# The samples' down product on two halves of TensorE's columns

## The chip, the cores and the metric

One Trainium2 chip, all 8 cores, each with the same program on its own data: one prompt sequence of 2048 tokens and 16 of the 128 running sequences (4 new tokens each, so 64 rows of samples). The metric is the device time of the slowest core, in microseconds.

## The reference

One layer of a hybrid decoder. For each row: a normed input product, a gated short convolution beside a retention with 8 heads, an output product added to the input (this sum is called x1 here), and then the part that the change touches:

```python
xn = _rmsnorm(x, norm2_g)
x = x + (jax.nn.silu(xn @ w_gate) * (xn @ w_up)) @ w_down
...
y_prompt = _rmsnorm(xp, final_norm_g)[:, N_META:]
y_sample = _rmsnorm(xs, final_norm_g)
```

D_MODEL is 1024 and the hidden width 2816 = 22 x 128. `w_down` turns 2816 hidden values of a row into 1024 output values. `_rmsnorm` divides a row by the root of its mean square (with 1e-6 added) and multiplies it by a gain per column. Inputs and outputs are f32; the products take bf16 operands.

## The kernel before

The program is written out by hand, one list of instructions for each engine, ordered among the engines by semaphores alone. Its stages are: norm and transposes of 18 tiles of rows, the convolution's products, the retention and the output product tile by tile, then the gate and up products (`gate_up`, lines 882 and 886) that fill HT, the hidden values, with hidden features on the partitions, and last the down product. x1 of each tile is stored in the output tensor (`yp` or `ys`) and read back in the last stage.

The last stage, the only one that changes, goes over 17 tiles in the order `DOWN` = 1 to 17. Tiles 1 to 16 are 128 rows of the prompt, tile 17 is the 64 rows of samples (`SAMPLE`; its index is `ZJ` = 16). For each tile:

- TensorE (line 927): with a tile's rows of HT as weights, WD is streamed, 22 products that accumulate for each part of the 1024 output columns. `dn_parts` gives the parts and the PSUM banks: 512 and 512 columns for a whole tile; 512, 256 and 256 for the samples, in three banks. The samples' weights are 128x64, on the lower 64 of the array's columns.
- VectorE (line 1344): adds each part to x1 in one of the four row buffers of X.
- ScalarE (line 1074): squares the row of 1024 columns and a constant column (1024 x 1e-6 as its square), and sums them.
- GpSimd (line 651): the sum to the power -1/2.
- VectorE (line 1358): row times that scalar times the gains (`gf`, which were multiplied by 32 once).
- SyncE: stores the tile (line 446; the last four at line 453) and loads x1 for the tile four later (line 383) when the store has landed.

For the samples, the last tile, the steps are cut differently. VectorE adds three parts, and multiplies the second half of the columns with the gains into `zg` (line 1349) as they come. ScalarE squares 768 columns (line 1082) and then 257 (line 1085); VectorE adds the two sums (line 1353); GpSimd takes the power; then VectorE scales the first half of the columns (line 1358) and ScalarE the second, from `zg` (line 1090), and each half is stored through its own queue (SyncE's line 453, ScalarE's line 1092). The buffer of `zg` lies in the space of the gate and up weights, as the change's new buffers do.

The change also uses a property of the layout: a product whose output lies in PSUM partitions 64 to 127 and has 64 columns of weights stands on the upper half of the array's columns. In the kernel before, none does.

Further lines that the prediction names: the score products (line 783) run on half of the array's rows each, once on the lower and once on the upper 64; line 771 is four whole-array transposes; the queries against the samples' states (line 732) are 64 products with 64-column weights and 64 columns streamed; line 1334 is the scaling of the gains.

Of the kernel before, what the change touches and what calls it, by code (L numbers as in the profile page):

```python
# [9 lines left out]
ALU = mybir.AluOpType  # L10
# [60 lines left out]
def rows(t):  # L71
    return 16 if t == 0 else (64 if t == SAMPLE else 128)
# [6 lines left out]
def mcol(t):  # L79
    return 128 * (t - 1)  # L80
# [53 lines left out]
def tile_item(t):  # L134
# [4 lines left out]

ENGINE_SEMS = (  # L140
    "pe_tr1", "pe_h", "pe_c", "pe_b", "pe_q", "pe_k", "pe_v", "pe_g", "pe_qtr", "pe_ktr", "pe_sc", "pe_pv", "pe_kv",
    "pe_rotr", "pe_skv", "pe_wo0", "pe_wo1", "pe_tr2", "pe_gate", "pe_up", "pe_dn0", "pe_dn1", "pe_dn2",
    "act_sq1", "act_xs1", "act_hsb", "act_cacc", "act_csq", "act_Sbf", "act_sg", "act_QK", "act_mixt",
    "act_sq2", "act_xs2", "act_silu", "act_ysq", "act_zsq", "act_zo",
    "dve_id", "dve_par", "dve_eps", "dve_gf", "dve_xs1", "dve_xt1", "dve_u", "dve_c1", "dve_c2", "dve_mix", "dve_rq", "dve_rk", "dve_v",
    "dve_gs", "dve_c", "dve_gr", "dve_ro", "dve_sa", "dve_pt", "dve_xa0", "dve_xa1", "dve_xt2",
    "dve_qtm", "dve_s0t", "dve_ht", "dve_xd0", "dve_xd1", "dve_xd2", "dve_zg", "dve_zs", "dve_yo",
    "pool_head", "pool_r1", "pool_car", "pool_q", "pool_k", "pool_S", "pool_gn", "pool_cg",
    "pool_r2", "pool_qtm", "pool_km", "pool_So", "pool_rf",
)  # L150
# [4 lines left out]
    "o_x0", "o_x1", "o_x2", "o_x3", "o_y0", "o_y1", "o_y2", "o_y3", "o_yz", "o_nrs0", "o_nrs1", "o_nc", "o_nrp",  # L155
)


# [53 lines left out]
def build_nc():  # L212
    nc = bass.Bass("TRN2", target_bir_lowering=False)

    def din(name, shape):
        return nc.dram_tensor(name, list(shape), F32, kind="ExternalInput").ap()

    def dout(name, shape):
        return nc.dram_tensor(name, list(shape), F32, kind="ExternalOutput").ap()
# [143 lines left out]
    with contextlib.ExitStack() as st:  # L363
# [6 lines left out]
        def x1_stored(w, j):  # L370

            w.wait_ge("o_x%d" % ((L_RES + j - 1) % 4), 16 * ((j - 1) // 4 + 1))

        def y_stored(w, j):

            w.wait_ge("o_y%d" % ((L_FIN + j) % 4), 16 * (j // 4 + 1))


        def sync_prog(e):
# [55 lines left out]
            w.wait_ge("pe_tr2", 17)  # L435
            e.dma_start(out=gf[:, :], in_=nf.partition_broadcast(128)).then_inc(S["d_gf"], 16)
            w.wait_ge("act_xs2", 17)
            for j, t in enumerate(DOWN):
                L = L_FIN + j
                x1_stored(w, ORDER.index(t))  # L440
                if j < 4:
                    for jj in range(14, 18):
                        x1_stored(w, jj)
                else:
# [5 lines left out]
            for j in range(len(DOWN) - 4, len(DOWN)):  # L450
                ncol = D if j < ZJ else 512
                w.wait_ge("dve_yo", j + 1)
                e.dma_start(out=y_rows(DOWN[j])[:, 0:ncol], in_=X[:rows(DOWN[j]), (L_FIN + j) % 4, 0:ncol]).then_inc(
                    S["o_y%d" % ((L_FIN + j) % 4)], 16)
            w.wait_ge("o_yz", 16)
            for j in range(len(DOWN) - 4, len(DOWN)):
                y_stored(w, j)
            w.wait_ge("o_nrs0", 16 * 4)
            w.wait_ge("o_nrs1", 16 * 4)
            w.wait_ge("o_nc", 16)  # L460
# [3 lines left out]
        def pool_prog(e):  # L464
# [180 lines left out]
            for j, t in enumerate(DOWN):  # L645
                n = rows(t)
                if j < ZJ:
                    w.wait_ge("act_ysq", j + 1)
                else:
                    w.wait_ge("dve_zs", 1)  # L650
                e.tensor_tensor(out=stat[:n, t, 5:6], in0=stat[:n, t, 4:5], in1=neghalf[:n, 0:1],  # L651
                                op=ALU.pow).then_inc(S["pool_rf"], 1)


        def pe_prog(e):
# [259 lines left out]
            for j, t in enumerate(DOWN):  # L915
                n = rows(t)
                w.wait_ge("dve_ht", tile_item(t))
                w.wait_ge("d_wd", 16 * 11)
                for q, (bk, o0, o1) in enumerate(dn_parts(j)):
                    if j < 4:  # L920
                        w.wait_ge("dve_ht", max(k for k in range(NGU) if bk in gu_banks(k)) + 1)
                    elif q < 2:
                        w.wait_ge("dve_xd%d" % q, j - 3)
                    else:
                        w.wait_ge("dve_xd0", j - 2)
                    for f in range(NFF):
                        ins = e.matmul(PB[bk][:n, 0:o1 - o0], lhsT=HT[:, f, mcol(t):mcol(t) + n],  # L927
                                       rhs=WD[:, f, o0:o1], start=(f == 0), stop=(f == NFF - 1))
                    ins.then_inc(S["pe_dn%d" % q], 1)


        def act_prog(e):
# [136 lines left out]
            for j, t in enumerate(DOWN[:ZJ]):  # L1069
# [7 lines left out]
            t = DOWN[ZJ]  # L1077
            n = rows(t)
            xz = X[:n, (L_FIN + ZJ) % 4, :]
            w.wait_ge("dve_xd1", ZJ + 1)  # L1080
            w.wait_ge("act_ysq", ZJ)
            e.activation(out=junk[:n, 0:768], in_=xz[:, 0:768], func=AF.Square,
                         accum_out=stat[:n, t, 6:7]).then_inc(S["act_zsq"], 1)
            w.wait_ge("dve_xd2", 1)
            e.activation(out=junk[:n, 768:D + 1], in_=xz[:, 768:D + 1], func=AF.Square,
                         accum_out=stat[:n, t, 7:8]).then_inc(S["act_zsq"], 1)
            w.wait_ge("dve_zg", 2)
            w.wait_ge("pool_rf", ZJ + 1)
            w.wait_ge("act_zsq", 2)
            e.activation(out=xz[:, 512:D], in_=zg[:n, :], func=AF.Copy, scale=stat[:n, t, 5:6]).then_inc(S["act_zo"], 1)  # L1090
            w.wait_ge("act_zo", 1)
            e.dma_start(out=y_rows(t)[:, 512:D], in_=xz[:, 512:D]).then_inc(S["o_yz"], 16)


        def dve_prog(e):
# [235 lines left out]
            for k in range(7, NGU):  # L1331
# [4 lines left out]
            for j, t in enumerate(DOWN):  # L1336
                n = rows(t)
                L = L_FIN + j
                ncol = D if j < ZJ else 512
                for q, (bk, o0, o1) in enumerate(dn_parts(j)):  # L1340
                    w.wait_ge("pe_dn%d" % q, j + 1 if q < 2 else 1)
                    x_loaded(w, L)
                    xr = X[:n, L % 4, o0:o1]
                    e.tensor_tensor(out=xr, in0=xr, in1=PB[bk][:n, 0:o1 - o0],  # L1344
                                    op=ALU.add).then_inc(S["dve_xd%d" % q], 1)
                    if j == ZJ and q:
                        w.wait_ge("dve_xd%d" % q, j + 1 if q < 2 else 1)
                        w.wait_ge("dve_gf", 1)
                        e.tensor_tensor(out=zg[:n, o0 - 512:o1 - 512], in0=xr, in1=gf[:n, o0:o1],
                                        op=ALU.mult).then_inc(S["dve_zg"], 1)  # L1350
                if j == ZJ:
                    w.wait_ge("act_zsq", 2)
                    e.tensor_tensor(out=stat[:n, t, 4:5], in0=stat[:n, t, 6:7], in1=stat[:n, t, 7:8],
                                    op=ALU.add).then_inc(S["dve_zs"], 1)
# [63 lines left out]
```

## Time and profile before

| | us |
|---|---|
| median of 3 runs | 851.82 |
| lowest, highest | 849.38, 929.92 |
| profiled execution | 851.17 |
| its span, slowest core (4) | 849.6 |
| spans of the 8 cores | 843.1 to 849.6 |
| TensorE busy | 803.5 (95%) |
| VectorE busy | 370.0 (44%) |
| ScalarE busy | 240.7 (28%) |
| GpSimd busy | 193.8 (23%) |

The profile is of one execution, on its slowest core; times within it are from the span's start. The execution's own time (851.17) holds some 1.6 us beside the span. A row of a timeline gives start and length in microseconds, the engine (PE is TensorE's products, PEld its weight loads, DVE VectorE, ACT ScalarE, POOL GpSimd; SPq and ACTq are queues that issue DMAs), line, operation, tensors and shapes; in brackets stands how long the engine had been idle before, and whose signal ended that. For TensorE `128*64` is the part of the array (rows by columns) that the instruction uses, and what follows is the shape streamed or loaded. A few records of products are missing from the trace (605 of 616 in one group), while weight loads are complete there.

### The profile page before, as it was taken

How to read it: one execution, taken by the hardware profiler on the slowest of the kernel's cores; microseconds unless marked ns; L12 is line 12 of the kernel's file. 1: busy time of each engine (PE TensorE's matmuls, PEld its weight loads, DVE VectorE, ACT ScalarE, POOL GpSimd, SP SyncE). 2: the span in 40 equal slices, each digit the busy share in tenths (PEclk: the TensorE clock that was granted, in tenths of full speed). 3: DMA queues.
4: the chain of work that ended last, by engine and by line, in shares of the span. 5: the costliest groups of instructions: out<-in, count | busy, mean ns of one | idle time of the engine just before them, and what ended most of it. 6: DMA issues, size and time to landing. Idle time of an engine off the chain costs nothing.

```text
span 849.6 us, 13713 instructions; the slowest of 8 cores (843.1 to 849.6 us)
## 1 busy us (share of the span) xinstructions
PE 803.5 (95%) x4904; PEld 427.7 (50%) x4958; DVE 370.0 (44%) x573; ACT 240.7 (28%) x448; POOL 193.8 (23%) x232
## 2 busy tenths in 40 slices
PE   2799997999989999899999999999999999999996
PEld 1664444555555455455555555555555544444444
DVE  2576666777858787642212122121221222322232
ACT  2376422345433444432111111111111101111111
POOL 2131014445565868420000000000000000000000
PEclk9899999999999999999999999999999999999999
DMA  7979906122112553217252525231211012233211
GB/s 156 206 213 197 200 1 127 42 84 74 67 72 76 134 161 116 88 50 192 51 100 50 100 51 95 55 75 25 51 25 26 1 49 100 100 124 124 99 62 62
DMA packets 23218, 78.25 MB, mean 92 GB/s; under 512 B 2656, under 2 KB 4448, under 8 KB 22384
## 3 DMA queue, kind: packets, MB, share of 16 engines
q0 software_dynamic: 7664, 27.92, 19.1%
q1 hardware_dynamic: 15120, 49.24, 16.6%
q8 instruction: 41, 0.67, 0.3%
q10 hardware_dynamic: 368, 0.21, 0.1%
q14 instruction: 25, 0.20, 0.1%
HBM read 85.68 MB, written 19.60 MB: 124 GB/s over the span
## 4 chain that ended last, share of the span: by engine, by line
PE 83%; POOL 5%; issue 5%; DVE 3%; DMA 3%; ACT 0%; POOLq 0%; DVEq 0%; SPq 0%; ACTq 0%
PE pb L927 19%; PE pb L882 19%; PE pb L886 19%; PE pb L675 10%; PE pb L684 9%; PE pb L793 3%; DMA sb_X<-xp 3%; POOL sb_ht L589 2%; POOL sb_wd L583 1%; PE pb L667 1%; POOL sb_gst L575 1%; DVE sb_wd L1119 1%; PE pb L802 0%; DVE sb_X L1249 0%; POOL sb_wd L561 0%
## 5 line engine op out<-in xcount | busy, mean ns | idle before, releaser
L882 PE MATMUL pb<-sb_xt,sb_gu 128*128 128x422 bf16 (+1 forms) x880 | 176.9, 344 | 1.8 <-DVE sb_wd L1300 1.8
L886 PE MATMUL pb<-sb_xt,sb_gu 128*128 128x422 bf16 (+1 forms) x880 | 175.5, 342 | 0.0
L1308 DVE TENSOR_TENSOR sb_ht<-pb,sb_sgate 128x422 bf16<-128x422 f32 (+1 forms) x110 | 65.9, 599 | 249.2 <-PE pb L886 249.2
L927 PE MATMUL pb<-sb_wd,sb_ht 128*128 128x512 bf16 (+2 forms) x755 | 160.8, 373 | 0.8
L1049 ACT ACTIVATE sb_sgate<-pb 128x422 f32<-128x422 f32 (+1 forms) x110 | 57.5, 523 | 247.5 <-PE pb L882 247.4
L684 PE MATMUL pb<-sb_ht,sb_xt 128*128 128x512 bf16 (+2 forms) x544 | 125.9, 382 | 1.4 <-issue 0.3
L882 PEld LDWEIGHTS pb<-sb_xt,sb_gu 128*128 128x128 bf16 x880 | 85.6, 97 | 74.2 <-issue 3.1
L886 PEld LDWEIGHTS pb<-sb_xt,sb_gu 128*128 128x128 bf16 x880 | 85.5, 97 | 72.4 <-issue 0.4
L927 PEld LDWEIGHTS pb<-sb_wd,sb_ht 128*128 128x128 bf16 (+1 forms) x770 | 76.1, 99 | 85.7 <-issue 0.4
L675 PE MATMUL pb<-sb_xt,sb_wd 128*128 128x512 bf16 (+2 forms) x567 | 91.6, 320 | 3.7 <-DVE sb_xt L1109 3.1
L684 PEld LDWEIGHTS pb<-sb_ht,sb_xt 128*128 128x128 bf16 (+2 forms) x560 | 53.8, 99 | 59.9 <-issue 2.5
L675 PEld LDWEIGHTS pb<-sb_xt,sb_wd 128*128 128x128 bf16 x576 | 50.6, 101 | 40.1 <-issue 4.0
L468 POOL DMA_DIRECT2D sb_gu<-gub x22 | 11.8, 539 | 240.8 <-PE pb L886 240.7
L793 PE MATMUL pb<-sb_ht 128*128 128x512 bf16 (+1 forms) x258 | 61.6, 380 | 0.8 <-issue 0.2
L1344 DVE TENSOR_TENSOR sb_X<-sb_X,pb 128x512 f32<-128x512 f32 (+2 forms) x35 | 23.5, 673 | 81.6 <-PE pb L927 81.6
L1074 ACT ACTIVATE sb_sgate<-sb_X 128x1025 bf16<-128x1025 f32 x16 | 17.0, 1062 | 136.4 <-DVE sb_X L1344 136.4
L651 POOL TENSOR_TENSOR sb_stat<-sb_stat,sb_neghalf 128x1 f32<-128x1 f32 (+1 forms) x17 | 9.2, 541 | 196.4 <-ACT sb_sgate L1074 188.0
L793 PEld LDWEIGHTS pb<-sb_ht 128*128 128x128 bf16 (+1 forms) x272 | 24.8, 99 | 26.2
L1358 DVE SCALAR_TENSOR_TENSOR sb_X<-sb_X,sb_stat,sb_xs 128x1024 f32<-128x1024 f32 (+1 forms) x17 | 21.3, 1253 | 35.3 <-POOL sb_stat L651 35.3
L489 POOL TENSOR_TENSOR sb_wd<-sb_wd 128x512 bf16<-128x512 f32 x16 | 20.3, 1268 | 64.6 <-DVE sb_wd L1119 64.6
L993 ACT ACTIVATE sb_xs<-sb_X,sb_stat 128x1024 bf16<-128x1024 f32 (+1 forms) x17 | 19.5, 1149 | 47.8 <-POOL sb_stat L569 47.8
L1117 DVE TENSOR_TENSOR sb_wd<-pb,sb_wd 128x512 f32<-128x512 f32 (+2 forms) x35 | 24.0, 686 | 15.1 <-PE pb L684 15.0
(111 smaller groups left out, 700.6 us busy)
## 6 DMA issues: line engine op xcount, KB each, us to landing
sb_X<-xp SPq DMA_DIRECT2D x32, 512.0 KB, 5.7
yp<-sb_X SPq DMA_DIRECT2D x32, 512.0 KB, 2.7
sb_gu<-gub POOLq DMA_DIRECT2D x22, 512.0 KB, 5.4
sb_X<-yp SPq DMA_DIRECT2D x16, 512.0 KB, 3.3
sb_wd<-wdb POOLq DMA_DIRECT2D x11, 512.0 KB, 7.4
sb_ht<-wretb POOLq DMA_DIRECT2D x4, 1024.0 KB, 22.3
sb_wd<-cwb POOLq DMA_DIRECT2D x3, 768.0 KB, 10.8
sb_wd<-srT SPq DMA_DIRECT2D x8, 256.0 KB, 3.1
```

The lines of the kernel that those rows point to most:

```text
L489: e.tensor_tensor(out=qrot[:n, :], in0=t1[:n, 0, :], in1=t2[:n, 0, :], op=ALU.add).then_inc(S["pool_q"], 1)
L675: ins = e.matmul(PB[bk][:, m0:m0 + c1 - c0], lhsT=CW[:, cc, br, kc, :], rhs=XT[:, kc, c0:c1], start=(kc == 0), stop=(kc == 7))
L684: ins = e.matmul(PB[bank][:n, :], lhsT=XT[:, kc, xcol(t):xcol(t) + n], rhs=WRET[:, kc, blk * 512:(blk + 1) * 512], start=(kc == 0), stop=( ...
L793: ins = e.matmul(PB[cb][:n, :], lhsT=MIXT[:, kc, mcol(t):mcol(t) + n], rhs=WOUT[:, kc, cb * 512:(cb + 1) * 512], start=(kc == 0), stop=(kc ...
L882: ins = e.matmul(PB[bg][:, :c1 - c0], lhsT=GU[:, f % 3, kc, 0:128], rhs=XT[:, kc, 16 + c0:16 + c1], start=(kc == 0), stop=(kc == 7))
L886: ins = e.matmul(PB[bu][:, :c1 - c0], lhsT=GU[:, f % 3, kc, 128:256], rhs=XT[:, kc, 16 + c0:16 + c1], start=(kc == 0), stop=(kc == 7))
L927: ins = e.matmul(PB[bk][:n, 0:o1 - o0], lhsT=HT[:, f, mcol(t):mcol(t) + n], rhs=WD[:, f, o0:o1], start=(f == 0), stop=(f == NFF - 1))
L1049: e.activation(out=sgate[:, k % 2, :c1 - c0], in_=PB[gu_banks(k)[0]][:, :c1 - c0], func=AF.Silu).then_inc(S["act_silu"], 1)
L1117: e.tensor_tensor(out=t1[:n, r, :].rearrange("p (h t d) -> p h t d", h=8, t=2), in0=p4, in1=cs_t[:n, t, 0:1, :].unsqueeze(1).to_broadcast( ...
L1308: e.tensor_tensor(out=HT[:, f, c0:c1], in0=PB[gu_banks(k)[1]][:, :c1 - c0], in1=sgate[:, k % 2, :c1 - c0], op=ALU.mult).then_inc(S["dve_ht ...
L1344: e.tensor_tensor(out=xr, in0=xr, in1=PB[bk][:n, 0:o1 - o0], op=ALU.add).then_inc(S["dve_xd%d" % q], 1)
L1358: e.scalar_tensor_tensor(out=X[:n, L % 4, 0:ncol], in0=X[:n, L % 4, 0:ncol], scalar=stat[:n, t, 5:6], in1=gf[:n, 0:ncol], op0=ALU.mult, op ...
```

## The change

The samples' tile leaves the common loop. Its two halves of 512 output columns go to the two halves of the array's columns: for each of the 22 hidden blocks one product writes columns 0 to 511 of the output into PSUM partitions 0 to 63, and the next writes columns 512 to 1023 into partitions 64 to 127 of the same bank. The result is a 128x512 tile, two partitions for a row. Its x1 is loaded in that shape (XZ), the gains too (gz). One addition, one square and one scaling take the place of those cut by columns. A row's sum of squares then lies on two partitions, 64 apart; a small f32 product with a constant matrix (`pairs`, a 2x2 tiling of the identity of 64) adds them and puts the sum on both. VectorE copies it out of PSUM, GpSimd takes the power on 128 partitions, and the two halves are stored through the same two queues. The constant column holds half of its square on each partition. The loads of XZ, gz and pairs are issued by SyncE at tile 5's turn, ahead of tile 1's store, behind a wait for the last gate/up product. The new code, cut to its core:

```diff
@@ SyncE
-            for j, t in enumerate(DOWN):
+            for j, t in enumerate(DOWN[:ZJ]):
...
+                if j == 4:
+                    x1_stored(w, SIDX)
+                    w.wait_ge("pe_up", NGU)
+                    for cb in range(2):
+                        e.dma_start(out=XZ[64 * cb:64 * cb + 64, 0:512], in_=ys[:, 512 * cb:512 * cb + 512]).then_inc(
+                            S["d_xz"], 16)
+                        e.dma_start(out=gz[64 * cb:64 * cb + 64, :],
+                                    in_=nf[512 * cb:512 * cb + 512].partition_broadcast(64)).then_inc(S["d_gz"], 16)
+                    e.dma_start(out=pairs[:, :], in_=pairs_d).then_inc(S["d_pairs"], 16)
+                if j >= 4:
                     w.wait_ge("dve_yo", j - 3)
...
+            w.wait_ge("dve_zo", 1)
+            e.dma_start(out=ys[:, 0:512], in_=XZ[0:64, 0:512]).then_inc(S["o_z0"], 16)
@@ TensorE
+            (bz, bs) = dn_banks(ZJ)
+            w.wait_ge("dve_xd0", ZJ - 3)
+            for f in range(NFF):
+                for cb in range(2):
+                    ins = e.matmul(PB[bz][64 * cb:64 * cb + 64, :], lhsT=HT[:, f, mcol(SAMPLE):mcol(SAMPLE) + 64],
+                                   rhs=WD[:, f, cb * 512:(cb + 1) * 512], start=(f == 0), stop=(f == NFF - 1),
+                                   skip_group_check=True)
+            ins.then_inc(S["pe_dz"], 1)
+            w.wait_ge("d_pairs", 16)
+            w.wait_ge("act_zsq", 1)
+            w.wait_ge("dve_xd1", ZJ - 3)
+            e.matmul(PB[bs][:, 0:1], lhsT=pairs[:, :], rhs=stat[:, SAMPLE, 6:7], start=True, stop=True).then_inc(
+                S["pe_zs"], 1)
@@ ScalarE
-            w.wait_ge("dve_xd1", ZJ + 1)
...
+            w.wait_ge("dve_ze", 1)
+            w.wait_ge("dve_zx", 1)
             w.wait_ge("act_ysq", ZJ)
+            e.activation(out=junk[:, 0:513], in_=XZ[:, 0:513], func=AF.Square,
+                         accum_out=stat[:, SAMPLE, 6:7]).then_inc(S["act_zsq"], 1)
+            w.wait_ge("dve_zo", 1)
+            e.dma_start(out=ys[:, 512:D], in_=XZ[64:128, 0:512]).then_inc(S["o_z1"], 16)
@@ VectorE
+                if j == 1:
+                    w.wait_ge("pe_up", NGU)
+                    e.memset(XZ[:, 512:513], (D * EPS / 2) ** 0.5).then_inc(S["dve_ze"], 1)
...
+            w.wait_ge("pe_dz", 1)
+            w.wait_ge("d_xz", 32)
+            e.tensor_tensor(out=XZ[:, 0:512], in0=XZ[:, 0:512], in1=PB[bz][:, :], op=ALU.add).then_inc(S["dve_zx"], 1)
+            w.wait_ge("dve_zx", 1)
+            w.wait_ge("d_gz", 32)
+            e.scalar_tensor_tensor(out=zg[:, :], in0=XZ[:, 0:512], scalar=32.0, in1=gz[:, :], op0=ALU.mult,
+                                   op1=ALU.mult).then_inc(S["dve_zg"], 1)
+            w.wait_ge("pe_zs", 1)
+            e.tensor_copy(out=stat[:, SAMPLE, 4:5], in_=PB[bs][:, 0:1]).then_inc(S["dve_zs"], 1)
+            w.wait_ge("dve_zg", 1)
+            w.wait_ge("act_zsq", 1)
+            w.wait_ge("pool_rf", ZJ + 1)
+            e.tensor_scalar(out=XZ[:, 0:512], in0=zg[:, :], scalar1=stat[:, SAMPLE, 5:6], scalar2=None,
+                            op0=ALU.mult).then_inc(S["dve_zo"], 1)
```

## Rows read from the trace of the kernel before

**Rows 1.** The spans and granted clocks of the cores; from the page, busy time by engine.

```profile
core 4: 849.6 us, clock 0.988
...
PE 803.5 (95%) x4904; PEld 427.7 (50%) x4958; DVE 370.0 (44%) x573; ACT 240.7 (28%) x448; POOL 193.8 (23%) x232
```

**Rows 2.** The chain of waits from 800 us on: start, length, what.

```profile
832.51 10.49 PE pb L927 x69
...
843.61 0.52 ACT sb_sgate L1085 x2
...
844.22 0.16 DVE sb_stat L1353
```

**Rows 3.** Groups by line and shape, 700 to 850 us: count, busy, mean.

```profile
L927 PE MATMUL pb<-sb_wd,sb_ht 128*128 128x512 bf16 x605 | 132.9, 379 | 0.7
L927 PEld LDWEIGHTS pb<-sb_wd,sb_ht 128*128 128x128 bf16 x616 | 60.3, 98 | 72.7
...
L927 PEld LDWEIGHTS pb<-sb_wd,sb_ht 128*64 128x64 bf16 x66 | 7.1, 110 | 2.8 <-issue 0.4
```

**Rows 4.** Order of time, 815 to 850 us: start, length, engine, what.

```profile
833.25 9.47 PEld L927 LDWEIGHTS pb<-sb_wd,sb_ht 128*64 128x64 bf16 x66 [0.42 <-issue]
833.43 0.69 DVE L1344 TENSOR_TENSOR sb_X<-sb_X,pb 128x512 f32<-128x512 f32 x1 [3.99 <-PE pb L927]
...
836.27 1.28 DVE L1358 SCALAR_TENSOR_TENSOR sb_X<-sb_X,sb_stat,sb_xs 128x1024 f32<-128x1024 f32 x1 [2.15 <-POOL sb_stat L651]
838.37 0.68 DVE L1344 TENSOR_TENSOR sb_X<-sb_X,pb 64x512 f32<-64x512 f32 x1 [0.81 <-PE pb L927]
...
843.10 0.41 DVE L1344 TENSOR_TENSOR sb_X<-sb_X,pb 64x256 f32<-64x256 f32 x1 [1.47 <-PE pb L927]
...
844.52 0.54 POOL L651 TENSOR_TENSOR sb_stat<-sb_stat,sb_neghalf 64x1 f32<-64x1 f32 x1 [8.42 <-DVE sb_stat L1353]
845.16 0.74 DVE L1358 SCALAR_TENSOR_TENSOR sb_X<-sb_X,sb_stat,sb_xs 64x512 f32<-64x512 f32 x1 [0.78 <-POOL sb_stat L651]
...
845.97 0.50 SPq L453 DMA_DIRECT2D ys<-sb_X  x1
```

**Rows 5.** The last stage: busy by engine, then granted clock, DMA share, GB/s.

```profile
681.00:846.00 165.00, 161.21 (x758) 76.06 (x770) 47.02 (x57) 20.57 (x37) 9.20 (x17) 1.00 0.24 91
```

**Rows 6.** Order of time on TensorE: loads at 243, scores at 266, transposes at 278.

```profile
243.17 1.81 PEld L732 LDWEIGHTS pb<-sb_gu,sb_ht 128*64 128x64 bf16 x32
...
266.35 0.41 PE L783 MATMUL pb<-sb_wd 64*128 64x128 bf16 x8
...
278.49 0.39 PE L771 MATMUL pb<-sb_ident,sb_wd 128*128 128x128 bf16 x4
```

**Rows 7.** Groups by line and shape, whole span.

```profile
L783 PE MATMUL pb<-sb_wd 64*128 64x128 bf16 x128 | 6.5, 218 | 2.9 <-ACT sb_wd L1036 2.8
...
L771 PE MATMUL pb<-sb_ident,sb_wd 128*128 128x128 bf16 x64 | 6.2, 219 | 0.1
L1082 ACT ACTIVATE sb_sgate<-sb_X 64x768 bf16<-64x768 f32 x1 | 0.8, 842 | 5.8 <-DVE sb_X L1344 5.8
L1085 ACT ACTIVATE sb_sgate<-sb_X 64x257 bf16<-64x257 f32 x1 | 0.4, 422 | 1.4 <-DVE sb_X L1344 1.4
L667 PE MATMUL pb<-sb_ident,sb_xs 16*128 16x16 bf16 x8 | 0.4, 169 | 9.3 <-DVE sb_xs L1102 9.3
L1334 DVE TENSOR_SCALAR sb_xs<-sb_xs 128x1024 f32<-128x1024 f32 x1 | 0.7, 683 | 0.0
```

**Rows 8.** DMA issues (KB each, us to landing), and one row of SyncE's queue.

```profile
yp<-sb_X SPq DMA_DIRECT2D x32, 512.0 KB, 2.7
...
ys<-sb_X ACTq DMA_DIRECT2D x1, 128.0 KB, 2.9
...
sb_xs<-nf SPq DMA_DIRECT2D x1, 512.0 KB, 5.6
...
695.29 0.34 SPq L446 DMA_DIRECT2D yp<-sb_X  x1
```

More of the change, by code:

```diff
@@ L154 @@
     "d_gu0", "d_gu1", "d_gu2", "d_wd", "d_gf",
-    "o_x0", "o_x1", "o_x2", "o_x3", "o_y0", "o_y1", "o_y2", "o_y3", "o_yz", "o_nrs0", "o_nrs1", "o_nc", "o_nrp",
+    "o_x0", "o_x1", "o_x2", "o_x3", "o_y0", "o_y1", "o_y2", "o_y3", "d_xz", "d_gz", "d_pairs", "o_z0", "o_z1", "o_nrs0", "o_nrs1", "o_nc", "o_nrp",
 )
@@ L230, in build_nc @@
     smP_d = din("smP", [128, 512])
+    pairs_d = din("pairs", [128, 128])
     yp = dout("yp", [SEQ, D]); ys = dout("ys", [64, D]); nrpT = dout("nrpT", [128, 256])
@@ L311, in build_nc @@
     R4.back()
+    XZ = R4.f32(514)
+    gz = R4.f32(512)
     zg = R4.f32(512)
+    pairs = R4.f32(128)
     R4.back()
@@ L449, in sync_prog @@
                 load_x(L, y_rows(t), rows(t))
-            for j in range(len(DOWN) - 4, len(DOWN)):
-                ncol = D if j < ZJ else 512
+            for j in range(ZJ - 4, ZJ):
                 w.wait_ge("dve_yo", j + 1)
-                e.dma_start(out=y_rows(DOWN[j])[:, 0:ncol], in_=X[:rows(DOWN[j]), (L_FIN + j) % 4, 0:ncol]).then_inc(
+                e.dma_start(out=y_rows(DOWN[j]), in_=X[:rows(DOWN[j]), (L_FIN + j) % 4, 0:D]).then_inc(
                     S["o_y%d" % ((L_FIN + j) % 4)], 16)
-            w.wait_ge("o_yz", 16)
-            for j in range(len(DOWN) - 4, len(DOWN)):
+            w.wait_ge("dve_zo", 1)
+            e.dma_start(out=ys[:, 0:512], in_=XZ[0:64, 0:512]).then_inc(S["o_z0"], 16)
+            for j in range(ZJ - 4, ZJ):
                 y_stored(w, j)
+            w.wait_ge("o_z0", 16)
+            w.wait_ge("o_z1", 16)
             w.wait_ge("o_nrs0", 16 * 4)
@@ L649, in pool_prog @@
                 else:
+                    n = 128
                     w.wait_ge("dve_zs", 1)
@@ L918, in pe_prog @@
                 w.wait_ge("d_wd", 16 * 11)
-                for q, (bk, o0, o1) in enumerate(dn_parts(j)):
+                if j == ZJ:
+                    break
+                for cb, bk in enumerate(dn_banks(j)):
                     if j < 4:
                         w.wait_ge("dve_ht", max(k for k in range(NGU) if bk in gu_banks(k)) + 1)
-                    elif q < 2:
-                        w.wait_ge("dve_xd%d" % q, j - 3)
                     else:
-                        w.wait_ge("dve_xd0", j - 2)
+                        w.wait_ge("dve_xd%d" % cb, j - 3)
                     for f in range(NFF):
-                        ins = e.matmul(PB[bk][:n, 0:o1 - o0], lhsT=HT[:, f, mcol(t):mcol(t) + n],
-                                       rhs=WD[:, f, o0:o1], start=(f == 0), stop=(f == NFF - 1))
-                    ins.then_inc(S["pe_dn%d" % q], 1)
+                        ins = e.matmul(PB[bk][:n, :], lhsT=HT[:, f, mcol(t):mcol(t) + n],
+                                       rhs=WD[:, f, cb * 512:(cb + 1) * 512], start=(f == 0), stop=(f == NFF - 1))
+                    ins.then_inc(S["pe_dn%d" % cb], 1)
+            (bz, bs) = dn_banks(ZJ)
[11 more added lines that the diff above has]
+                S["pe_zs"], 1)
         def act_prog(e):
@@ L1335, in dve_prog @@
                             op0=ALU.mult).then_inc(S["dve_gf"], 1)
-            for j, t in enumerate(DOWN):
+            for j, t in enumerate(DOWN[:ZJ]):
                 n = rows(t)
                 L = L_FIN + j
-                ncol = D if j < ZJ else 512
-                for q, (bk, o0, o1) in enumerate(dn_parts(j)):
-                    w.wait_ge("pe_dn%d" % q, j + 1 if q < 2 else 1)
-                    x_loaded(w, L)
[L1343 to L1354, printed above, removed]
+                if j == 1:
+                    w.wait_ge("pe_up", NGU)
+                    e.memset(XZ[:, 512:513], (D * EPS / 2) ** 0.5).then_inc(S["dve_ze"], 1)
+                for cb in range(2):
+                    w.wait_ge("pe_dn%d" % cb, j + 1)
+                    x_loaded(w, L)
+                    xr = X[:n, L % 4, cb * 512:(cb + 1) * 512]
+                    e.tensor_tensor(out=xr, in0=xr, in1=PB[dn_banks(j)[cb]][:n, :],
+                                    op=ALU.add).then_inc(S["dve_xd%d" % cb], 1)
                 w.wait_ge("pool_rf", j + 1)
@@ L1390 @@
         "cwb": cwb, "wretb": wretb, "woutb": woutb, "gub": gub, "wdb": wdb,
-        "cs": cs, "tabs": tabs, "identf": identf, "smP": smP,
+        "cs": cs, "tabs": tabs, "identf": identf, "smP": smP, "pairs": c(np.tile(np.eye(64, dtype=np.float32), (2, 2))),
     }
```

31 lines of the change are left out of this document (6 added, 25 removed).

## The prediction

> **What bounds the kernel now.** I first read the spans and clocks of the cores. The slowest core, 4, spans 849.6 us of the profiled execution's 851.17 us [rows 1]; every core runs this same program, so what shortens its end shortens all eight. That execution stands 0.65 us below the median shown (851.82) and 1.8 above the lowest run (849.38). The sum is made against 851.17.
>
> Next the busy shares: TensorE is busy 95% of the span [rows 1]. Then the chain of waits at the end [rows 2]: TensorE runs without a break until 843.0 us, and behind it stands a tail of small steps, each waiting for the one before: addition, square, sum, power, scaling, store. So two things set the end: how long the last product (the samples' tile) takes, and how long the tail behind it is. The change touches only these.
>
> Then the end in order of time, and groups by shape. The 14 whole tiles of the last stretch take 132.9 us for the 616 products that their 616 weight loads stand for, 216 ns each [rows 3]. The samples' tile has 64 rows and costs as much: its first weight load is at 833.25, the addition behind its 22 products of 512 columns starts at 838.37, and the one behind its 44 products of 256 columns at 843.10 [rows 3, 4]. These 44 take 4.73 us, 107.5 ns each, half of 216: time follows the columns streamed, and half of the array's columns is idle. The granted clock is 1.00 (2.4 GHz) from 681 to 846 [rows 5].
>
> **The change, part by part.**
>
> *The product.* 22 of 512 and 44 of 256 columns become 44 of 512, alternating between the two halves of the array's columns. If both halves stream at once, a pair costs 216 ns and 22 pairs take 4.75 us, what the first 22 products take today. The addition behind them then starts where the 64x512 one starts now, 838.37; the second half follows the first by between nothing and one load-and-product step (57 ns, below), so I take 838.40. Against 843.10 this is **-4.70 us**.
>
> Do parts of the array overlap at all? The trace has no product on the upper half of the columns, but it has row halves. The score products run on 64*128 parts: eight of 128 columns lie within 0.41 us, one lasting 0.22, so they start (0.41-0.22)/7 = 27 ns apart, while four whole-array products of 128 columns lie within 0.39, (0.39-0.22)/3 = 57 ns apart [rows 6, 7]. Two row halves do stream together. That is the nearest row, and I take it for column halves.
>
> Weight loads double to two in 216 ns. Each row of a 64-column load says 110 ns, and two in turn would be 220 ns. But in the 64 products with 64-column weights and 64 columns streamed, 32 loads lie in 1.81 us, so a load with its product takes at most 57 ns [rows 6]. Two are 114 ns and hide under 216.
>
> The Trainium skill ("TensorEngine Tiling (Array Packing)", Restrictions) says that column tiling disables the fast weight load. If its price were the full 110 ns of a row, a pair would cost 220 ns, 0.1 us more over 22 pairs; the 57 ns step of this trace speaks against it.
>
> Switching from whole-array to 128*64 weights is there already (0.42 us of idle ahead of the first load [rows 4]).
>
> *The tail.* Before, from the last addition's start (843.10) to the store's issue (845.97) it is 2.87 us [rows 2, 4]. After, from the addition's start:
> - Addition on 128x512: 0.69 (the row at 833.43); to ScalarE 0.10 (843.10+0.41 to 843.61).
> - Square of 513 columns, between 0.42 (257) and 0.84 (768) [rows 7]: 0.42 + 256 x 0.42/511 = 0.63, and 0.10 for the accumulator's read as far as it sticks out (the pair takes 0.52, the square 0.42 [rows 2]).
> - To TensorE 0.09. The product that sums pairs, f32, one column, is new and nothing like it is in the trace. Lower end: one load and one short product, 98 ns and 169 ns [rows 3, 7] = 0.27. Upper end: four of each in turn, at the same 267 ns: about 1.1. It is one small product on an idle engine, nearest the lower row but in f32; I take 0.5.
> - To VectorE 0.10; a copy of one column 0.16 (0.15 for the sum that it replaces); to GpSimd 0.15, power 0.54, back 0.10 [rows 4].
> - Scaling of 128x512 by a TENSOR_SCALAR: 0.68 for 1024 columns; additions of 256 and 512 columns, 0.41 and 0.69, give a fixed part of about 0.14, so 0.14+0.54/2 = 0.41 [rows 4, 7]. To the issue 0.07.
>
> Sum: 0.69+0.10+0.63+0.10+0.09+0.5+0.10+0.16+0.15+0.54+0.10+0.41+0.07 = 3.64, **+0.77 us** (+0.5 to +1.4 by the ends). The product with the gains (64x512 SCALAR_TENSOR_TENSOR 0.74) is on VectorE beside the square (0.73) and the pair product (0.5), so it is covered by about half a microsecond; without the cover it would cost at most 0.74. The stores are again 64x512 each, one from SyncE's and one from ScalarE's queue, and land in up to 2.9 us [rows 8]: no change. ScalarE's store now waits for VectorE's last step, but nothing is queued behind it.
>
> *What is late next.* Tile 16's own end: its scaling runs 836.27 to 837.55 [rows 4], and VectorE must be free at 838.40. It is, by 0.85 us. Its store is issued by about 837.7 and lands in 2.7 us [rows 8], by 840.4, before the samples' stores are issued (838.40+3.64 = 842.04). So nothing takes the place of the removed product.
>
> *Moved loads.* SyncE issues five loads (x1 twice, gains twice, the pairs' matrix) before tile 1's store in place of one later. They wait for the last gate/up product, as their space is the gate/up weights'. Queued behind them is tile 1's store at 695.29 and a load behind that. Five issues of 0.34 to 0.50 us end by 681.0+2.5 = 683.5, 12 us before that store, and land in about 6 us (the gains' load took 5.6) [rows 8]; first use is at 838. Cost nothing; without that cover 2.5 us once. VectorE's write of one column is some 0.1 us ahead of tile 2's addition, in 4 us of idle. SyncE's store of tile 13 no longer has the samples' load behind it. All at nothing.
>
> **Sum.** 851.17 - 4.70 + 0.77 = 847.24: **847.2 us**, chance 0.82. With the unknown prices 847.0 to 847.9; with the spread of the runs (849.38 to 851.82 around 851.17) 845.2 to 848.7.
>
> **Rivals.**
> - *Column halves don't overlap* (the change does not do what it says). 44 products of 216 ns are 9.50 us, what 4.75+4.73 = 9.48 are today; only the longer tail is left: 851.17+0.02+0.77 = 852.0 us. For it: there is no row of column halves, and both write the same PSUM bank, which the row halves did not. Against: [rows 6]. 0.08.
> - *One load in each pair isn't hidden.* 216+57 = 273 ns, 22 x 0.057 = 1.25 us more: 848.5 us. The Trainium skill ("TensorE: Matmul & The Clock Gate", Part 3) has three column tiles of N=512 at 2.38 times, 79% of three; an estimate by that share for two is 1.59 times, 6.0 us for the product and 848.4. Against: loads were overlapped in the score products [rows 6]. 0.05.
> - *Slower: each change of column half drains the array.* Then a product costs its whole duration, 380 ns [rows 3], instead of 216: 44 x 0.380 = 16.7, 7.2 us more than 9.48; with the tail 859.2 us. The point from which the change loses is a step of (9.48-0.77)/44 = 198 ns. For it: the 0.42 us idle on entering 128*64. Against: the score products change row halves without it. 0.03.
> - 0.02 is left for what I don't see.
>
> **Range and chances.** 844.5 to 851.0 us holds the first case with a little more scatter below, and the 848.5 one; the 852.0 and 859.2 cases are left out, with some of the scatter. About 2% (17 us) is what a measurement of this kernel can tell from no change, and none of the cases reaches it: within 2% 0.97, faster 0.01, slower 0.02 for the unseen.
>
> **What would show each step.** Overlap: 44 products of 128*64 within about 5 us, and VectorE's 128x512 addition of the samples some 5.0 us after tile 16's second one; 9.5 us means none, 6 us half, over 10 us drains. Tail: from that addition's start to the store's issue 3.6 us, with TensorE's one product under 0.8. Loads: five issues near 681 us, and tile 1's store no later after its scaling. I would be wrong if something before the last tile moved, since nothing there should, or if VectorE were still at tile 16 when the product ends.

## The result

The changed kernel takes 847.52 us (median of 12 runs; 852.62 for the kernel before beside it). The ratio of the two is 0.9949, 95% interval 0.9936 to 0.9963: 4.3 us less, 3.2 to 5.5 by the interval, clear of noise and well within 2%. It compares the means, 847.7 and 852.1 us, of the executions outside a second, slower state, in which the cores of one die show a lower granted clock (1 of the 12 of the changed kernel, 3 of the 12 of the kernel before). The medians lie 5.1 us apart, inside the same interval. On a later occasion the ratio was 0.9956 (0.9943 to 0.9970), 3.8 us. The forecast was 847.2 us, that is 3.9 us less.

The profiled execution took 847.45 us, its slowest core, 0, spans 845.8. The end of that core in order of time (start, length, engine, line, what, idle before):

```profile
833.39 4.46 PEld L945 LDWEIGHTS pb<-sb_wd,sb_ht 128*64 128x64 bf16 x44 [0.42 <-issue]
833.39 4.94 PE L945 MATMUL pb<-sb_wd,sb_ht 128*64 128x512 bf16 x44
...
836.41 1.28 DVE L1367 SCALAR_TENSOR_TENSOR sb_X<-sb_X,sb_stat,sb_xs 128x1024 f32<-128x1024 f32 x1 [2.15 <-POOL sb_stat L661]
838.51 0.69 DVE L1372 TENSOR_TENSOR sb_gu<-sb_gu,pb 128x512 f32<-128x512 f32 x1 [0.82 <-PE pb L945]
839.35 0.64 ACT L1104 ACTIVATE sb_sgate<-sb_gu 128x513 bf16<-128x513 f32 x1 [3.79 <-DVE sb_gu L1372]
839.38 0.69 DVE L1375 SCALAR_TENSOR_TENSOR sb_gu<-sb_gu 128x512 f32<-128x512 f32 x1 [0.18 <-DVE sb_gu L1372]
839.89 0.19 ACT L1104 ACTIVATION_READ_ACCUMULATOR sb_sgate<-sb_gu 128x1 f32 x1
840.29 0.30 PEld L952 LDWEIGHTS pb<-sb_stat,sb_gu 128*128 128x128 f32 x2 [2.44 <-issue]
840.33 0.35 PE L952 MATMUL pb<-sb_stat,sb_gu 128*128 128x1 f32 x2 [1.99 <-ACT sb_sgate L1104]
840.78 0.16 DVE L1378 COPY sb_stat<-pb 128x1 f32<-128x1 f32 x1 [0.71 <-PE pb L952]
841.09 0.54 POOL L661 TENSOR_TENSOR sb_stat<-sb_stat,sb_neghalf 128x1 f32<-128x1 f32 x1 [4.85 <-DVE sb_stat L1378]
841.74 0.49 DVE L1382 TENSOR_SCALAR sb_gu<-sb_gu,sb_stat 128x512 f32<-128x512 f32 x1 [0.80 <-POOL sb_stat L661]
842.30 0.50 SPq L462 DMA_DIRECT2D ys<-sb_gu  x1
```

Read it against [rows 4] in three intervals, all within one core, so that what differs from execution to execution ahead of the last tile falls out. From the samples' first weight load to the last addition's start it was 843.10-833.25 = 9.85 us and is 838.51-833.39 = 5.12: **-4.73 us**. From that addition to the store's issue it was 845.97-843.10 = 2.87 and is 842.30-838.51 = 3.79: **+0.92 us**. Together -3.81 us. The third runs from the issue of the stores to the end of the span: it was 849.6-845.97 = 3.6 and is 845.8-842.30 = 3.5, **-0.13 us** by the records in full (3.61 to 3.65 us on the eight cores before, 3.49 to 3.50 after). All three give -3.94 us, inside the interval of the timed runs. The 44 products, each with a record of 0.38 us, lie within 4.94 us, 22 steps of 216 ns and 0.2: two stream at a time.

The chain of waits of the same core, from the end of the whole tiles on (start, length, what):

```profile
832.65 0.81 PE pb L937 x3
833.46 4.89 PE pb L945 x44
...
838.51 0.70 DVE sb_gu L1372
...
839.35 0.73 ACT sb_sgate L1104 x2
840.08 0.24 issue
840.33 0.37 PE pb L952 x2
...
841.74 0.49 DVE sb_gu L1382
```

TensorE's unbroken stretch now ends at 838.4 where it ended at 843.0 [rows 2], and one new link stands in the tail, the f32 product, with 0.24 us of issue ahead of it. In the order of time it is an x2 of products and of loads: the one product of the program became two passes.

### The profile page after: what moved, and what is told of

It reads as the page before. It is cut to its first block, busy times and chain, and to the rows that moved or that the text cites. A ratio compares the mean times of both kernels' runs of the same rounds, so it can differ in the third digit from the quotient of the medians.

```text
span 845.8 us, 13671 instructions; the slowest of 8 cores (839.5 to 845.8 us)
## 1 busy us (share of the span) xinstructions
PE 799.9 (95%) x4884; PEld 423.3 (50%) x4938; DVE 369.1 (44%) x571; ACT 239.2 (28%) x445; POOL 194.4 (23%) x232
## 4 chain that ended last, share of the span: by engine, by line
PE 83%; issue 5%; POOL 5%; DVE 3%; DMA 2%; ACT 0%; POOLq 0%; DVEq 0%; SPq 0%; ACTq 0%
PE pb L892 19%; PE pb L896 19%; PE pb L937 18%; PE pb L685 10%; PE pb L694 10%; PE pb L803 3%; DMA sb_X<-xp 2%; POOL sb_ht L598 2%; POOL sb_wd L592 1%; PE pb L677 1%; POOL sb_gst L584 1%; DVE sb_wd L1134 1%; PE pb L945 1%; PE pb L812 0%; DVE sb_X L1264 0%
## 5 line engine op out<-in xcount | busy, mean ns | idle before, releaser
L937 PE MATMUL pb<-sb_wd,sb_ht 128*128 128x512 bf16 x689 | 151.2, 379 | 0.8
L937 PEld LDWEIGHTS pb<-sb_wd,sb_ht 128*128 128x128 bf16 x704 | 68.9, 98 | 83.0
L1362 DVE TENSOR_TENSOR sb_X<-sb_X,pb 128x512 f32<-128x512 f32 x32 | 22.0, 689 | 77.3 <-PE pb L937 77.3
L661 POOL TENSOR_TENSOR sb_stat<-sb_stat,sb_neghalf 128x1 f32<-128x1 f32 x17 | 9.2, 541 | 192.8 <-ACT sb_sgate L1098 188.0
L1367 DVE SCALAR_TENSOR_TENSOR sb_X<-sb_X,sb_stat,sb_xs 128x1024 f32<-128x1024 f32 x16 | 20.6, 1285 | 34.9 <-POOL sb_stat L661 34.9
```

Source lines behind the costliest of these rows:

```text
L937: ins = e.matmul(PB[bk][:n, :], lhsT=HT[:, f, mcol(t):mcol(t) + n], rhs=WD[:, f, cb * 512:(cb + 1) * 512], start=(f == 0), stop=(f == NFF ...
L1362: e.tensor_tensor(out=xr, in0=xr, in1=PB[dn_banks(j)[cb]][:n, :], op=ALU.add).then_inc(S["dve_xd%d" % cb], 1)
L1367: e.scalar_tensor_tensor(out=X[:n, L % 4, 0:D], in0=X[:n, L % 4, 0:D], scalar=stat[:n, t, 5:6], in1=gf[:n, :], op0=ALU.mult, op1=ALU.mult) ...
```

## The experiments

### Both halves on one half of the columns

```diff
+            w.wait_ge("dve_xd1", ZJ - 3)
...
-                    ins = e.matmul(PB[bz][64 * cb:64 * cb + 64, :], ...
+                    ins = e.matmul(PB[(bz, bs)[cb]][0:64, :], ...
```

> The changed kernel with both halves of the output on the lower half of the array's columns, the second half in a bank of its own; VectorE adds the first bank's 128 partitions as before, so the second half of the samples' output is left wrong. Everything behind the product is unchanged. Theory (the gain is the two column halves streaming at once): the 44 products take 44 x 216 ns = 9.5 us instead of 4.8, the run is 4.7 us longer than the changed kernel's, about 852.2, or 0.1% above the kernel before (its longer tail alone, 0.9 us). Rival (the gain comes from having only 44 loads and products in place of 66, or from loads that alternate): the product stays near 5 us and the run near 847.5.

Measured: 853.32 us, ratio to the kernel before 1.0008 (0.9996 to 1.0019). Order of time, slowest core:

```profile
834.43 9.68 PE L946 MATMUL pb<-sb_wd,sb_ht 128*64 128x512 bf16 x44
...
844.29 0.69 DVE L1373 TENSOR_TENSOR sb_gu<-sb_gu,pb 128x512 f32<-128x512 f32 x1 [5.56 <-PE pb L946]
...
845.67 0.19 ACT L1105 ACTIVATION_READ_ACCUMULATOR sb_sgate<-sb_gu 128x1 f32 x1
...
846.00 0.35 PE L953 MATMUL pb<-sb_stat,sb_gu 128*128 128x1 f32 x2 [1.88 <-ACT sb_sgate L1105]
...
847.97 0.50 SPq L462 DMA_DIRECT2D ys<-sb_gu  x1
```

The same 44 loads and 44 products take 9.68 us instead of 4.94 when all stand on the lower columns. So the 4.73 us come from the two halves streaming at once and not from fewer instructions or from alternation. (This run also spreads the products over two banks; the next one keeps the changed kernel's one bank and takes 8.85.) What is left of the change without overlap is the longer tail, and the timed runs put that at 0.7 us (-0.3 to +1.6).

The run shows one thing more. The wait for `dve_xd1` stands ahead of the 44 products here, since they write the second bank too, and the helper that issues waits leaves out one already made; in the changed kernel it stands behind the wait for the square, though what it waits for happened long before. From the square's end to the f32 product it is 846.00-845.86 = 0.14 us here and 840.33-840.08 = 0.25 in the changed kernel, and the tail is 847.97-844.29 = 3.68 instead of 3.79. Both differences are there on all eight cores. So a wait that has nothing left to wait for, put behind the last signal, costs TensorE 0.11 us.

### All products of one half, then all of the other

```diff
-            for f in range(NFF):
-                for cb in range(2):
+            for cb in range(2):
+                for f in range(NFF):
```

> The changed kernel with the two loops of the product swapped: all 22 products of the lower half of the columns, then all 22 of the upper half; same instructions, same result. Theory (only neighbours in the order of issue overlap): 22 x 216 ns twice, 9.5 us, about 852.2 in all, the first product of the upper half starting some 4.75 us after the first of the lower. Rival (TensorE takes a product for the free half from further down its queue): the score products of the kernel before start in pairs 12 ns apart though all four of one half are issued ahead of the other's, so 4.8 us here too or something between, up to 22 products deep; 847.5.

Measured: 852.67 us, ratio 0.9998 (0.9983 to 1.0014). Order of time, slowest core:

```profile
833.17 8.85 PE L945 MATMUL pb<-sb_wd,sb_ht 128*64 128x512 bf16 x44
```

The product takes 8.85 us. Neither figure that was expected fits, 9.5 or 4.8; it is the "something between" of the rival, 0.83 us short of the 9.68 without overlap. Six stretches of one microsecond show where (busy time of the product's instructions, their count, clock, DMA):

```profile
834.00:835.00 1.00, 1.00 (x7) 1.00 0.00 0
835.00:836.00 1.00, 1.00 (x7) 1.00 0.07 16
836.00:837.00 1.00, 1.00 (x6) 1.00 0.00 0
837.00:838.00 1.00, 1.00 (x11) 1.00 0.00 0
838.00:839.00 1.00, 1.00 (x7) 1.00 0.62 258
839.00:840.00 1.00, 1.00 (x6) 1.00 0.64 266
```

Only in the stretch at which one half hands over to the other do eleven products fall into a microsecond instead of six or seven. The records don't name the half, but their starts tell it: 18 single ones, then four pairs, then 18 single ones. So the first upper product starts 3.91 us after the first lower one, 6 ns after the 19th lower one has, with three lower ones still waiting. That made a new theory: TensorE passes up to three products that wait for a busy half and starts the next one for a free half. It would also explain what the forecast leaned on in [rows 6], the scores, issued four and four on the row halves.

### Groups of 4 and groups of 11

```diff
-            for f in range(NFF):
-                for cb in range(2):
+            for (f, cb) in [(f, cb) for a in range(0, NFF, 4) for cb in range(2) for f in range(a, min(a + 4, NFF))]:
```

> The changed kernel with the product issued in groups: 4 products of the lower column half, then 4 of the upper, and so on; same result. In the run with 22 and 22 the first upper product started when the 19th of the lower did, that is with three of the lower still waiting. Theory (TensorE starts a product for the free half past up to three waiting ones for the busy half): groups of 4 overlap wholly, 44 products within 4.9 to 5.0 us. Rival (the overlap there was an effect of the last products only, and neighbours must alternate): groups of 4 overlap by one product or so per group, 7 us or more.

> The same with groups of 11, four groups in all. Theory (each group starts when the group before it has begun its 8th of 11, three waiting, unless its own half is busy): starts at 0, 7, 14 and 21 steps of 216 ns, end at 32 steps, 6.9 us and a last product's 0.2 more, 7.1 us. Rival (overlap once at the end only): 9.7 - 0.85 = 8.85 us.

Order of time, slowest core, the run with groups of 4:

```profile
834.31 4.96 PE L944 MATMUL pb<-sb_wd,sb_ht 128*64 128x512 bf16 x44
```

and the run with groups of 11:

```profile
833.98 7.18 PE L944 MATMUL pb<-sb_wd,sb_ht 128*64 128x512 bf16 x44
```

4.96 us where 4.9 to 5.0 was expected, 7.18 where 7.1 was. With the alternating order (4.94) and the 22 and 22 (8.85; by the same rule 40 steps of 216 ns and 0.2) one rule gives all four. In the records of the run with groups of 11, each of the three later groups starts 6 ns after the eighth product of the group before it: three waiting again. Each of the two runs is a single execution (848.40 and 850.17 us in all), which is enough, as the rivals were over 1.5 us away within the trace. Every product here has a weight load of its own, so whether the three are counted in products or in instructions isn't shown.

### A quarter of the columns

```diff
-                    ins = e.matmul(PB[bz][64 * cb:64 * cb + 64, :], ...
-                                   rhs=WD[:, f, cb * 512:(cb + 1) * 512], ...
+                    ins = e.matmul(PB[bz][64 * cb:64 * cb + 64, 0:128], ...
+                                   rhs=WD[:, f, cb * 512:cb * 512 + 128], ...
```

> The changed kernel with only the first 128 columns of each half streamed (the other three quarters of the samples' output are left out), to see what 44 weight loads of 64 columns cost when little is streamed. Theory of the prediction (a 64-column load with its product takes at most 57 ns, and the loads of two halves follow one another): a pair takes up to 114 ns, 22 pairs 2.5 us. Rival A (loads of the two halves run beside each other, as the records of the changed kernel start in twos): a pair takes 53 to 57 ns, 1.2 us. Rival B (a load takes the 110 ns of its record): 220 ns a pair, 4.8 us, no shorter than with 512 columns.

Order of time, slowest core:

```profile
833.76 1.26 PEld L945 LDWEIGHTS pb<-sb_wd,sb_ht 128*64 128x64 bf16 x44 [0.42 <-issue]
833.76 1.42 PE L945 MATMUL pb<-sb_wd,sb_ht 128*64 128x128 bf16 x44
...
836.78 1.28 DVE L1367 SCALAR_TENSOR_TENSOR sb_X<-sb_X,sb_stat,sb_xs 128x1024 f32<-128x1024 f32 x1 [2.15 <-POOL sb_stat L661]
837.98 0.68 DVE L1372 TENSOR_TENSOR sb_gu<-sb_gu,pb 128x512 f32<-128x512 f32 x1
```

Rival A holds: 22 pairs start within 1.42-0.22 = 1.2 us, 57 ns from pair to pair, what one product of 128 columns takes on the whole array [rows 6]. Two loads of 64 columns hide in that, so at 512 columns they are nowhere near a bound. The row at 837.98 shows the other limit: the addition has no idle time before it and comes right behind tile 16's scaling. The product took 3.5 us less here, but the addition starts 4.22 us after the first load instead of 5.12: a shorter product would have gained nothing beyond 0.9 us, as VectorE is busy with tile 16 until then.

### Without the f32 product

```diff
-            e.matmul(PB[bs][:, 0:1], lhsT=pairs[:, :], rhs=stat[:, SAMPLE, 6:7], start=True, stop=True).then_inc(
-                S["pe_zs"], 1)
...
-            w.wait_ge("pe_zs", 1)
-            e.tensor_copy(out=stat[:, SAMPLE, 4:5], in_=PB[bs][:, 0:1]).then_inc(S["dve_zs"], 1)
+            w.wait_ge("act_zsq", 1)
+            w.wait_ge("d_pairs", 16)
+            e.tensor_copy(out=stat[:, SAMPLE, 4:5], in_=stat[:, SAMPLE, 6:7]).then_inc(S["dve_zs"], 1)
```

> The changed kernel without the f32 product that sums pairs of partitions: VectorE copies each partition's own sum instead, so the samples' scale is left wrong. My theory: in the changed kernel it is 0.70 us from the square's end (840.08) to the copy's start (840.78), of which about 0.1 is the signal that remains; the time from the samples' addition to the store's issue falls from 3.79 to about 3.18 us. Rival (the step is hidden beside the product with the gains on VectorE): that product ends at 840.07, so it could hide only up to there: the tail would fall by less than 0.2.

Order of time, slowest core:

```profile
840.64 0.69 DVE L1367 TENSOR_TENSOR sb_gu<-sb_gu,pb 128x512 f32<-128x512 f32 x1 [0.82 <-PE pb L945]
...
842.37 0.15 DVE L1374 COPY sb_stat<-sb_stat 128x1 f32<-128x1 f32 x1 [0.17 <-ACT sb_sgate L1099]
...
843.88 0.50 SPq L462 DMA_DIRECT2D ys<-sb_gu  x1
```

The tail is 3.24 us, 0.55 shorter than 3.79 (3.18 was expected). The f32 product is on the path with nearly all that it takes; it is not hidden. The time of this single execution, 848.91 us, can't tell half a microsecond; the tail in the trace can.

### The sum of pairs on VectorE

```diff
-            e.matmul(PB[bs][:, 0:1], lhsT=pairs[:, :], rhs=stat[:, SAMPLE, 6:7], start=True, stop=True).then_inc(
-                S["pe_zs"], 1)
...
-            e.tensor_copy(out=stat[:, SAMPLE, 4:5], in_=PB[bs][:, 0:1]).then_inc(S["dve_zs"], 1)
+            w.wait_ge("act_zsq", 1)
+            w.wait_ge("d_pairs", 16)
+            e.tensor_copy(out=stat[0:64, SAMPLE, 7:8], in_=stat[64:128, SAMPLE, 6:7]).then_inc(S["pe_zs"], 1)
+            e.tensor_copy(out=stat[64:128, SAMPLE, 7:8], in_=stat[0:64, SAMPLE, 6:7]).then_inc(S["pe_zs"], 1)
+            w.wait_ge("pe_zs", 2)
+            e.tensor_tensor(out=stat[:, SAMPLE, 4:5], in0=stat[:, SAMPLE, 6:7], in1=stat[:, SAMPLE, 7:8],
+                            op=ALU.add).then_inc(S["dve_zs"], 1)
```

> The changed kernel with the sum of pairs on VectorE in place of the f32 product and its copy: two copies of 64 partitions that exchange the halves' sums, then an addition; same result. By the rows of the changed kernel and of the run without the product: small VectorE steps take 0.15 each and a signal to itself about 0.1, so from the square's end to the sum it is 0.1+0.15+0.1+0.1+0.15 = 0.6 us where it was 0.86 (840.08 to 840.94). Theory: the time from the samples' addition to the store's issue falls from 3.79 to about 3.5 us. Rival (exchanging partitions on VectorE is slow, or the product with the gains is now in the way): no change or longer.

Order of time, slowest core:

```profile
840.70 0.69 DVE L1367 TENSOR_TENSOR sb_gu<-sb_gu,pb 128x512 f32<-128x512 f32 x1 [0.82 <-PE pb L945]
...
842.43 0.15 DVE L1374 COPY sb_stat<-sb_stat 64x1 f32<-64x1 f32 x1 [0.17 <-ACT sb_sgate L1099]
842.61 0.15 DVE L1375 COPY sb_stat<-sb_stat 64x1 f32<-64x1 f32 x1
842.87 0.16 DVE L1377 TENSOR_TENSOR sb_stat<-sb_stat 128x1 f32<-128x1 f32 x1
843.17 0.54 POOL L661 TENSOR_TENSOR sb_stat<-sb_stat,sb_neghalf 128x1 f32<-128x1 f32 x1 [4.74 <-DVE sb_stat L1377]
...
844.38 0.50 SPq L462 DMA_DIRECT2D ys<-sb_gu  x1
```

The tail is 844.38-840.70 = 3.68 us, 0.11 shorter and not 0.3. The steps themselves were as expected (0.15, 0.15, 0.16); what I had sized too small is the signals around them. From the square's end to GpSimd's start it was 1.01 us (840.08 to 841.09 in the changed kernel) and is 0.90. The product was no bad choice for this sum: with its waits in the order of the run on one half it has the same tail, 3.68 us. (The exchange too has a second wait behind the square's signal, for `d_pairs`; no run moves that one.)

### A version in two pieces

The product in two pieces of 256 columns of each half, in two banks, with the first piece's addition ahead of tile 16's scaling, squares of 256 and 257 columns, and the sum of pairs as in the run above.

```diff
+ZP = ((0, 256), (256, 512))
...
+            for p, (c0, c1) in enumerate(ZP):
+                for f in range(NFF):
+                    for cb in range(2):
+                        ins = e.matmul(PB[(bz, bs)[p]][64 * cb:64 * cb + 64, 0:c1 - c0],
+                                       lhsT=HT[:, f, mcol(SAMPLE):mcol(SAMPLE) + 64],
+                                       rhs=WD[:, f, cb * 512 + c0:cb * 512 + c1], ...
```

> A version meant to beat both kernels, same result: the product in two pieces of 256 columns of each half (in two banks), the first piece's addition ahead of tile 16's scaling on VectorE, squares of 256 and 257 columns, and the sum of pairs on VectorE by exchanging halves; no f32 product. By rows: behind the last product an addition of 256 columns (0.41) and a square of 257 (0.42) stand in place of 0.69 and 0.64, and the sum is some 0.3 shorter. Theory: from the last addition's start to the store's issue about 3.0 us instead of 3.79, the product as long as before (a pair of 128 columns took 56 ns, so a pair of 256 takes 109 and the loads stay hidden), in all 0.7 us less than the changed kernel. Rival (VectorE becomes the bound between the two pieces: tile 16's scaling and the first piece's steps delay the last addition past the product's end): no gain, with idle time before the last addition gone and its start 0.3 us or more late.

> The changed kernel once more, beside the version in two pieces on the same chip. Its time should be 0.5% below the kernel before (4.3 us; the sum of the prediction was 3.9) and 0.7 us above the version in two pieces by the theory, equal to it by the rival.

Measured beside each other: 0.9954 (0.9941 to 0.9968) for two pieces, 0.9956 (0.9943 to 0.9970) for the changed kernel. The two can't be told apart. Order of time of the changed kernel, slowest core:

```profile
833.95 4.94 PE L945 MATMUL pb<-sb_wd,sb_ht 128*64 128x512 bf16 x44
...
842.85 0.50 SPq L462 DMA_DIRECT2D ys<-sb_gu  x1
```

Order of time of the version in two pieces, slowest core:

```profile
835.69 5.00 PE L949 MATMUL pb<-sb_wd,sb_ht 128*64 128x256 bf16 x88
...
840.88 0.16 DVE L1397 TENSOR_TENSOR sb_stat<-sb_stat 128x1 f32<-128x1 f32 x1
840.99 0.42 DVE L1356 TENSOR_TENSOR sb_gu<-sb_gu,pb 128x256 f32<-128x256 f32 x1
841.50 0.42 ACT L1105 ACTIVATE sb_sgate<-sb_gu 128x257 bf16<-128x257 f32 x1 [2.02 <-DVE sb_gu L1356]
...
844.20 0.50 SPq L463 DMA_DIRECT2D ys<-sb_gu  x1
```

From the product's start to the store's issue it is 844.20-835.69 = 8.51 us, against 842.85-833.95 = 8.90 in the changed kernel. So 0.4 us is there in the trace, and 0.7 was expected. The rival is half right: the second addition has no idle time before it, since VectorE is still at the first piece's small steps; it starts 5.30 us after the first product where the product's end (5.00) and a signal would allow about 5.1. The rest is the sum of pairs, as above. Against runs that scatter by 1 to 2 us, 0.4 us is nothing to build on.

## Why the prediction was right, and where it was off

**The whole.** The mechanism held: the product halves, the tail behind it grows, and nothing else moves. That the figures agree as closely as they do (847.2 for 847.5 us) is in part luck. The forecast starts from 851.17 us, one execution, 0.9 us below the mean of 852.1; the gain in the timed runs was 4.3 us and not 3.9. And the -3.93 us of the sum against the -3.94 of the traces come from two misses that cancel: the tail, below, and the stores, which were put at no change and end the span 0.13 us sooner behind their issue. (One bound is added up wrongly: 847.9 with the spread of the runs is 848.6 at most, not 848.7; nothing hangs on it.)

**The product, -4.70 us: measured -4.73.** The first run shows its mechanism by taking it away: on one column half 9.68 us. That row halves which overlap speak for column halves held. In the records the second half starts 3 to 4 ns behind the first, not up to 57. Of the rivals, no overlap (852.0 us, 0.8 above the kernel before) is what the run on one half gives, 0.7 us above the kernel before. In the changed kernel both halves write one bank of PSUM and still overlap, so the doubt that the prediction named there is gone. An unhidden load (848.5 us) and a drain at each change of half (859.2) didn't happen: 22 pairs fit in 4.94 us.

The Trainium skill ("TensorE: Matmul & The Clock Gate", Part 3) has three column tiles at 2.38 times, from which the prediction worked out an estimate of 6.0 us for this product. The trace shows 4.94 us against 9.68 for the same 44 on one half, 1.96 times. Here two column tiles cost next to nothing over one, and the measurement decides. The Trainium skill (the same page and part) says that products start and complete in program order; the hand-over at 22 and 22 shows an upper product starting ahead of three lower ones issued before it, so the order holds at most within one half.

**The weight loads, at nothing: right, for a stronger reason than was given.** I bounded a 64-column load with its product by 57 ns, one after the other, 114 for two. With 128 columns streamed a pair took 57 ns in all. In the changed kernel itself the stretch of the product reads (length, then busy time of TensorE's products, of its loads, of VectorE, ScalarE and GpSimd, clock, DMA):

```profile
833.39:838.33 4.94, 4.94 (x45) 2.41 (x44) 1.97 (x2) 1.15 (x2) 0.54 (x1) 1.00 0.01 3
```

44 loads with records of 110 ns would be 4.84 us one after the other and cover 2.41: the loads of the two halves run beside each other.

**The tail, +0.77 us: measured +0.92**, the term that was mis-sized. By its parts:

| | forecast | measured |
|---|---|---|
| addition to the square's start | 0.79 | 0.84 |
| square and accumulator's read | 0.73 | 0.73 |
| to TensorE, product, to VectorE | 0.69 | 0.70 |
| copy, to GpSimd | 0.31 | 0.31 |
| power, to VectorE | 0.64 | 0.65 |
| scaling, to the store's issue | 0.48 | 0.56 |

Half of the miss is the scaling, 0.49 us where half of the streamed part of a 1024-column one gave 0.41. The other part is the signal from the addition to the square, 0.15 where I took 0.10 from the 256-column step. Behind that signal ScalarE has a second wait here, for its own square of tile 16, long done; with one wait, before and in the version in two pieces (840.99+0.42 to 841.50), it is 0.10 and 0.09. The f32 product, for which the trace of before had no row, was forecast at 0.09 and 0.5 and took 0.24 and 0.37: the sum came out by luck, as its parts were off by 0.15 and 0.13 in opposite directions. It ran as two passes (x2 in the rows). Of the 0.24 ahead of it, 0.11 is the wait for `dve_xd1` that stands behind the square's, as the run on one half shows. With the satisfied waits put ahead of the signal, the tail would be 3.79-0.11-0.06 = 3.62 us (an estimate from these rows; no run has both), close to the 3.64 of the forecast.

**What is late next: right and close.** VectorE had 0.82 us between tile 16's scaling and the addition (0.85 forecast), and the run with a quarter of the columns used it up.

**The moved loads, at nothing: right.** SyncE's queue and VectorE's scaling of tile 1 in the changed kernel:

```profile
681.60 0.48 SPq L446 DMA_DIRECT2D sb_gu<-ys  x1
...
684.04 0.59 SPq L450 DMA_DIRECT2D sb_gu<-pairs  x1
...
694.06 1.28 DVE L1367 SCALAR_TENSOR_TENSOR sb_X<-sb_X,sb_stat,sb_xs 128x1024 f32<-128x1024 f32 x1 [2.25 <-POOL sb_stat L661]
695.42 0.35 SPq L453 DMA_DIRECT2D yp<-sb_X  x1
```

The five issues took 3.0 us, up to 0.60 each, not 2.5; they end at 684.6, and tile 1's store follows its scaling by 0.08 us. The run with the loads at their old place wasn't made, since nothing is late here.

What stays open: why the timed gain is 4.3 us on one occasion and 3.8 on another. Both intervals hold the 3.9 of the traces, so nothing has to be explained. Open too is why the span ends 0.13 us sooner behind the stores' issue; ScalarE's store lands in 2.6 us where it took 2.9 [rows 8].

## What to carry to other kernels

A product with 64 rows of output wastes half of the array as long as its parts stand in the same columns; placing them in different partitions of PSUM halved its time here (4.94 us for 9.68), and only the order of issue (neighbours, or groups of four) had to be right. Put the price of the layout into the same sum: two partitions for a row means that a row's sum crosses partitions, and here the longer tail took back a fifth of what the product gained. In a tail of dependent steps count the signals between them as carefully as the steps: splitting or moving work there gave 0.1 to 0.4 us where the steps alone promised 0.3 to 0.7. And issue waits that are satisfied early ahead of the one that comes last: in the order written, two of them cost this tail some 0.17 us, an estimate from the rows above and as much as its whole miss.

## What the runs showed of the hardware

- A product for a free half of the columns starts ahead of up to three earlier ones that wait for the busy half: 8.85 us for 22 and 22, 7.18 for groups of 11, 4.96 for groups of 4, 4.94 alternating, 9.68 on one half. At each hand-over with more than three waiting, exactly three were passed.
- Weight loads for the two halves run beside each other: 44 of them within 1.26 us, two every 57 ns.
- Two column halves may write the same PSUM bank at full rate, 216 ns for a pair of 512 columns.
- An f32 product of one column with 128x128 weights is two loads and two products, 0.37 us on the chain. Ahead of it stand 0.14 us from the square's end, and 0.25 with one more wait behind the square's.
- A satisfied wait behind the last signal costs 0.11 us on TensorE (0.25 against 0.14, on all eight cores) and 0.06 on ScalarE (0.15 against 0.09).
